# LayerNorm sums of a conv branch: bf16 matmuls over eight chunks, or f32 running sums on Pool and one f32 matmul

**Trace summary.** One profiled execution on the slowest core, in us unless ns is written; L12 is line 12 of the kernel. 1 busy time (PEld: TensorE's weight loads), 2 busy tenths in 40 slices (PEclk: granted clock), 3 DMA queues, 4 the chain that ended last, 5 costly groups with the idle time before them and its releaser, 6 DMA issues.

```text
span 1544.5 us, 24767 instructions; the slowest of 8 cores (1534.5 to 1544.5 us)
## 1 busy us (share of the span) xinstructions
PE 1489.7 (96%) x9180; PEld 784.5 (51%) x9180; DVE 548.4 (36%) x1134; ACT 328.9 (21%) x751; POOL 94.5 (6%) x94
## 2 busy tenths in 40 slices
PE   6999989898999899999999999999999999999997
PEld 3544545554444466644456654446664445665443
DVE  5622677675574722221122221122222112222116
ACT  4623222221544521100011110001110001111222
POOL 0100000000000000000000000000000000000360
PEclk9999999999999999999999999999999999999999
DMA  9896475565845246537533453346433543364336
GB/s 300 170 130 65 82 107 101 99 118 132 261 86 87 33 71 132 106 55 145 84 56 55 74 91 55 55 63 93 64 55 62 92 65 56 57 93 71 55 55 245
DMA packets 112293, 149.61 MB, mean 97 GB/s; under 512 B 4273, under 2 KB 92081, under 8 KB 109777
## 3 DMA queue, kind: packets, MB, share of 16 engines
q0 software_dynamic: 92432, 91.85, 41.0%
q1 hardware_dynamic: 19474, 55.65, 11.5%
q10 hardware_dynamic: 272, 0.52, 0.1%
HBM read 215.61 MB, written 15.99 MB: 150 GB/s over the span
## 4 chain that ended last, share of the span: by engine, by line
PE 90%; DVE 3%; DMA 3%; issue 2%; SPq 2%; ACT 1%; DVEq 0%; ACTq 0%
PE pb L617 32%; PE pb L634 32%; PE pb L600 7%; PE pb L390 6%; PE pb L432 4%; PE pb L444 4%; DMA xs<-xin 2%; SPq L1323 1%; DMA MT<-UT 1%; PE pb L470 1%; PE pb L373 1%; PE sc L373 0%; PE sc L470 0%; PE pb L508 0%; PE sc L488 0%
## 5 line engine op out<-in xcount | busy, mean ns | idle before, releaser
L617 PE MATMUL pb<-xT,W 128*128 128x384 bf16 x3072 | 500.2, 326 | 0.2 <-issue 0.2
L634 PE MATMUL pb<-W,AT 128*128 128x512 bf16 x2304 | 497.9, 379 | 0.0
L617 PEld LDWEIGHTS pb<-xT,W 128*128 128x128 bf16 x3072 | 300.4, 98 | 198.9 <-issue 0.4
L634 PEld LDWEIGHTS pb<-W,AT 128*128 128x128 bf16 x2304 | 225.4, 98 | 271.4
L859 ACT ACTIVATE rtmp<-pb 128x384 f32<-128x384 f32 x192 | 94.5, 492 | 774.4 <-PE pb L617 774.4
L1227 DVE TENSOR_TENSOR AT<-rtmp 128x384 bf16<-128x384 f32 x192 | 107.2, 558 | 391.5 <-ACT rtmp L859 391.5
L1238 DVE TENSOR_TENSOR h<-h,pb 128x512 f32<-128x512 f32 x144 | 99.0, 688 | 379.0 <-PE pb L634 379.0
L390 PE MATMUL pb<-W,xT 128*128 128x512 bf16 x416 | 95.7, 384 | 0.0
L432 PE MATMUL pb<-xT,W 128*128 128x384 bf16 (+1 forms) x384 | 73.1, 347 | 0.9 <-ACT QT L742 0.9
L700 ACT ACTIVATE sqscr<-h 128x512 bf16<-128x512 f32 x72 | 45.5, 632 | 120.1 <-DVE h L1238 89.1
L444 PE MATMUL pb<-xT,W 128*128 128x384 bf16 (+1 forms) x384 | 68.2, 331 | 0.0
(11 more groups left out here) (147 smaller groups left out, 829.8 us busy)
## 6 DMA issues: line engine op xcount, KB each, us to landing
W<-w_up POOLq DMA_DIRECT2D x16, 2048.0 KB, 17.5
W<-w_down POOLq DMA_DIRECT2D x16, 2048.0 KB, 15.6
MT<-UT SPq DMA_DIRECT2D x128, 104.0 KB, 2.6
xs<-xin SPq DMA_DIRECT2D x10, 1024.0 KB, 9.5
W<-w_in POOLq DMA_DIRECT2D x8, 1024.0 KB, 20.1
W<-w_out POOLq DMA_DIRECT2D x4, 2048.0 KB, 16.4
y<-h SPq DMA_DIRECT2D x8, 1024.0 KB, 4.5
h<-xin SPq DMA_DIRECT2D x3, 2304.0 KB, 16.0
```

The lines of the kernel that those rows point to most:

```text
L617: ins = e.matmul(PB[n % 4][:, 0:384], W[tile % 2][:, kc, fc * 128:(fc + 1) * 128], xT2[:, kc, tg * 384:(tg + 1) * 384], start=(kc == 0), s ...
L634: ins = e.matmul(PB[6 + k][:], AT[:, c, (b - 1) * 128:b * 128], W[tile % 2][:, c, :], start=(c == 0), stop=(c == 15))
```

**Old kernel.**

- time, median of 3: 1542.04 us (1541.52 to 1543.5)
- the profiled execution: 1546.14 us, its span 1544.5 us
- cores: 1534.5 to 1544.5 us, granted clock 0.987 to 0.991
- busy share: TensorE, its weight loads, VectorE, ScalarE, Pool: 96%, 51%, 36%, 21%, 6%
- chain that ended last: 90% TensorE, 3% VectorE, 3% DMA

**Task.**

```python
def conv_branch(u_hist, w_dw, b_dw, ln_g, ln_b):
    y = lax.conv_general_dilated(u_hist, w_dw[:, None, :], ...)      # causal, depthwise, width 31
    yf = (y + b_dw).astype(jnp.float32)
    mu = jnp.mean(yf, axis=-1, keepdims=True)                        # over 1024 channels
    var = jnp.mean(jnp.square(yf - mu), axis=-1, keepdims=True)
    yn = (yf - mu) * lax.rsqrt(var + LN_EPS) * ln_g + ln_b
    return jax.nn.silu(yn)

# the layer: xn = RMSNorm(h); q, k, v, a, b = split(xn @ w_in); u = a * sigmoid(b)
#            h = h + concat(attention(q, k, v), conv_branch(u)) @ w_out
#            h = h + relu(RMSNorm(h) @ w_up)**2 @ w_down;  final RMSNorm
```

**Modification.** Pool makes, after each conv chunk, a running f32 sum of yT and of its square over the chunks, per partition and token (ysum, ysqs; ysqt holds a chunk's square). Each of the six sums over partitions is then one matmul in f32, with a matrix of ones in f32. ScalarE's casts and squares go away. The matmuls stand behind other output tiles than before, Pool's weight loads stand elsewhere between its other instructions, and ScalarE takes mean and reciprocal deviation of each token group together.

```diff
-        onesf = alloc("onesf", [1, 128], F32)
+        onesf = alloc("onesf", [128, 128], F32)
...
-        yb = alloc("yb", [128, 8, 384], BF16, at=offs["xnb0"])
-        ysq = alloc("ysq", [128, 8, 384], BF16, at=offs["gbc"])
+
+        ysum = alloc("ysum", [128, 1152], F32, at=offs["ATc"] + 13312)
+        ysqs = alloc("ysqs", [128, 1152], F32, at=offs["xnb0"] + 8192)
+        ysqt = alloc("ysqt", [128, 384], F32, at=offs["xnb0"] + 12800)
...
-        LN_PE = {5 + 2 * j: (j // 2, j % 2) for j in range(6)}
-        LN_DVE = {9: [("v", 0, 0)], 12: [("v", 1, 0)], 16: [("v", 2, 0)]}
+        LN_PE = {i: (j // 2, j % 2) for j, i in enumerate((8, 9, 10, 11, 13, 14))}
+        LN_DVE = {11: [("v", 0, 0)], 13: [("v", 1, 0)], 16: [("v", 2, 0)]}
...
-            e.wait_ge(s_yb, 2 * tg + q + 1)
-            for c in range(8):
-                ins = e.matmul(PB[LB[tg][q]][:, 0:384], ones[:], (yb, ysq)[q][:, c, :], start=(c == 0), stop=(c == 7))
-            ins.then_inc(s_lm, 1)
+            e.wait_ge((s_ys, s_yq)[q], 22 + tg)
+            e.matmul(PB[LB[tg][q]][:, 0:384], onesf[:], (ysum, ysqs)[q][:, tg * 384:(tg + 1) * 384], start=True,
+                     stop=True).then_inc(s_lm, 1)
...
-        def act_ln(e, tg, q):
-            src = yT[:, :, tg * 384:(tg + 1) * 384]
-            if tg == 0:
-                e.wait_ge(s_y, 24)
-                if q == 1:
-                    e.wait_ge(d_m, 2048)
-            else:
-                e.wait_ge(s_lm, 2 * tg + q - 1)
-            if q == 0:
-                e.activation(out=yb[:], in_=src, func=AF.Copy).then_inc(s_yb, 1)
-            else:
-                e.activation(out=ysq[:], in_=src, func=AF.Square).then_inc(s_yb, 1)
-
...
-            act_ln(e, 0, 0)
-            act_ln(e, 0, 1)
-            act_ln(e, 1, 0)
-            act_mean(e, 0)
-            act_ln(e, 1, 1)
-            act_ln(e, 2, 0)
-            act_mean(e, 1)
-            act_ln(e, 2, 1)
-            act_mean(e, 2)
             for tg in range(3):
+                act_mean(e, tg)
                 act_rstd(e, tg)
...
+        def pool_ysum(e, c):
+            for tg in range(3):
+                n = 3 * c + tg
+                r = slice(tg * 384, (tg + 1) * 384)
+                if tg == 0:
+                    e.wait_ge(s_y, 3 * c + 3)
+                yv = yT[:, c, r]
+                if c == 0:
+                    e.tensor_copy(ysum[:, r], yv).then_inc(s_ys, 1)
+                    e.tensor_tensor(out=ysqs[:, r], in0=yv, in1=yv, op=ALU.mult).then_inc(s_yq, 1)
+                    continue
+                if c > 1 or tg > 0:
+                    e.wait_ge(s_yq, n)
+                e.tensor_tensor(out=ysqt[:], in0=yv, in1=yv, op=ALU.mult).then_inc(s_yt, 1)
+                e.wait_ge(s_ys, n - 2)
+                e.tensor_tensor(out=ysum[:, r], in0=ysum[:, r], in1=yv, op=ALU.add).then_inc(s_ys, 1)
+                e.wait_ge(s_yt, n - 2)
+                e.tensor_tensor(out=ysqs[:, r], in0=ysqs[:, r], in1=ysqt[:], op=ALU.add).then_inc(s_yq, 1)
+
...
             for c in range(2, 8):
                 pool_hist(e, c)
-                if c in (2, 4):
-                    pool_load_w(e, 5 + (c - 2) // 2)
-            for t in range(7, len(wtiles)):
+                if c % 2 == 0:
+                    pool_load_w(e, 4 + c // 2)
+                pool_ysum(e, c - 2)
+            pool_ysum(e, 6)
+            pool_load_w(e, 8)
+            pool_ysum(e, 7)
+            for t in range(9, len(wtiles)):
                 pool_load_w(e, t)
```

More of the change, by code:

```diff
@@ L232, in build_nc @@
         d_ncp = sem("d_ncp")
-        s_yb = sem("s_yb")
+        s_ys = sem("s_ys")
+        s_yt = sem("s_yt")
+        s_yq = sem("s_yq")
         s_lm = sem("s_lm")
@@ L641, in pe_program @@
             for q in range(4):
-                e.matmul(PB[q][:], onesf[:], grow[:, q * 512:(q + 1) * 512], start=True, stop=True).then_inc(s_gm, 1)
+                e.matmul(PB[q][:], onesf[0:1, :], grow[:, q * 512:(q + 1) * 512], start=True, stop=True).then_inc(s_gm, 1)
             e.wait_ge(s_ident, 1)
@@ L803, in act_silu @@
                 e.wait_ge(s_cm, 24)
+                e.wait_ge(s_lm, 6)
             e.activation(out=ATc[:, c, c0:c1], in_=yT[:, c, c0:c1], func=AF.Silu, scale=convp[:, c, 1:2],
@@ L1129, in dve_center @@
             e.wait_ge(s_mean, tg + 1)
-            e.wait_ge(s_yb, 2 * tg + 2)
+            e.wait_ge(s_yq, 22 + tg)
             e.tensor_tensor(out=yv, in0=yv, in1=mean[tg][:].unsqueeze(1).to_broadcast([128, 4, 384]),
@@ L1371, in sp_program @@
             e.wait_ge(s_lm, 6)
+            e.wait_ge(d_m, 2048)
             e.dma_start(out=gbc[:], in_=gains_d[1].partition_broadcast(128)).then_inc(d_gbc, 16)
```

**Effect.** About level: a run takes 0.38% more time than it did.

The changed kernel takes 1547.9 us (1547.09 at the least), against 1542.46 us for the kernel before in the same set of runs: a ratio of 1.0038, 95% interval 1.0026 to 1.005, or 5.4 us more. 1537.7 us were forecast.

A forecast was written before the change was run, and what follows sets the result against it. Where the change acts first, TensorE was taken as the bound; 3.5 us from the sums plus 1.5 from the later load minus 0.7 for the earlier one, about 4.3 us gained, gave 1537.7 us, range 1533 to 1544.

The forecast's parts named there:

- the sums: Output projection: six LayerNorm sums as f32 matmuls take 4.0 to 4.9 us instead of 7.96, 3 to 4 us less.
- Pool's time and the conv: In the conv: Pool's 69 operations take some 0.95 us each, end near 404 us before TensorE asks, and slow VectorE little.
- The strongest way to the slow side: Conv: Pool's arithmetic slows VectorE by a tenth, moved loads stall twice; 8 us lost, 1546 us; slower given 0.12.
- the size of the collision: Second projection tile's load leaves some 12 us later, freeing last chunk's shifted copies but meeting the residual's: 1.5 us gained.
- The other moved load: The load before the second projection tile's moves forward into the shift of chunk 5: 0.7 us charged as loss.

**Why the prediction was wrong.**

**The main cause.** The change made the kernel slower because Pool's new sums stand in the queue ahead of a weight load. That load of 2 MB, of weights for the output projection, went out 12 us later, together with the first 1.0 and 1.25 MB of the residual h, to which the output tiles are added; on the slowest core these landed after 16.9 and 26.5 us instead of 9.8 and 13.8 us, and TensorE, which could not go on until VectorE had added the first output tiles to the residual, stood still 8.8 us in the mean of eight cores. With that one load put back ahead of the sums, and nothing else, the kernel took 0.9982 of the time of before (0.9971 to 0.9992) instead of 1.0038. With the load alone held back in the kernel before, which has no sums on Pool, the same standstill came, 4.5 to 6.5 us on every core, and the MLP began 5.3 us later. With the load behind all of Pool's sums, after the residual, TensorE did not wait for the residual at all, though Pool's arithmetic was the same; the tile that needs the load then waited 8.57 us for it.

**Right: the sums.** Six f32 sums were put at 4.0 to 4.9 us and took 3.9 us (0.65 us each) against 7.96 us for the bf16 ones. The Trainium skill, page "FP8 and Floating Point Precision", section "TensorE Precision Notes", says that true f32 takes four passes through the array; this trace agrees, with 0.65 us for one f32 sum of 384 columns against 1.30 us for eight bf16 matmuls of as many, which makes 0.163 us for each bf16 pass and four times that for the f32 sum. With the load put back, the MLP began 4.4 us sooner than before (3.3 us with both moved loads put back), which is the size of this term.

**Right in kind: Pool's time and the conv.** Pool's operations were put at 0.95 us each and took 0.82 to 1.23 us in the mean of a group. They were to end near 404 us, and did with the load put back; in the changed kernel they ended near 407 us, before TensorE, late by then, asked for the sums. The conv stage ended within 1 us of before (367.8 against 366.8 us in the mean), less than the cores differ among themselves. The strongest way to the slow side that I named, Pool's arithmetic slowing VectorE, did not happen in a size that counts: with all of that arithmetic in place and the load back, the kernel was faster than before.

**Wrong: the size of the collision.** The prediction saw that the load would leave 12 us later and free the shifted copies of the last chunk, DMAs for which TensorE waited ahead of the last conv, and even that it "now meets the residual's". It put the net at 1.5 us gained, and this is the step that failed. Measured, the freeing was worth 1.9 us (the last conv ended at 387.9 instead of 389.8 us in the mean of the cores), and the meeting cost a wait of 8.8 us. The load went out ahead of and beside a transfer with a harder deadline, and that deadline was not worked out: in the kernel before, the first residual part landed 9.8 us after its issue at about 380.5 us, that is near 390.3 us, and VectorE's first residual add came at 392.4 us. There were 2 us of slack, and with the load beside it that part took 5.7 us longer in the mean of the cores. The freeing itself used up the slack: with the last conv sooner, VectorE stood ready for that add at 387.8 us on the slowest core of the changed kernel, 8.3 us after the issue of the residual, so that even the 9.8 us of before would have been too long. The other moved load, charged 0.7 us, showed no cost: the MLP began at 525.6 us with that load left in its new place and at 526.7 us with it put back too.

**What the wait brought with it.** In the windows view the stretch of 390 to 394 us of the changed kernel has no TensorE work; the next, 394 to 398 us, has a granted clock of 0.50, the lower of the two levels (1.2 GHz). The columns are the stretch, its length, busy us and counts of TensorE, its weight loads, VectorE, ScalarE and Pool, the granted clock, the DMA share and GB/s:

```profile
390.00:394.00 4.00, 0.00 (x0) 0.00 (x0) 0.00 (x0) 0.00 (x0) 0.00 (x0) 1.00 1.06 216
394.00:398.00 4.00, 0.68 (x2) 0.29 (x3) 1.51 (x3) 0.00 (x0) 0.00 (x0) 0.50 1.04 190
```

The 32 matmuls behind the wait took 8.77 us; 16 at the full clock took 3.62 us in the kernel before, twice that is 7.24 us, so some 1.5 us came on top of the wait. The kernel before has the same loss in another place: on four of its cores the last conv, after a wait of 2.1 to 3.6 us for the shifted copies, took 5.6 to 7.0 us, at a granted clock of 0.57 to 0.82 in the stretch of 386 to 390 us; in the changed kernel, where that wait is all but gone, it took 4.1 us on all eight. That is part of the 1.9 us.

**The account,** in means of the eight cores. The last conv ended 1.9 us sooner. From its end to the first MLP matmul the kernel before took 140.2 us and the kernel with the load put back 136.0 us; these 4.3 us are the sums. The changed kernel took 147.0 us, 11.0 us more than with the load put back: 8.8 us of them are the wait for the residual, and of the other 2.3 us the lower clock behind it explains a part. Together, 11.0 less 4.3 less 1.9, the MLP began 4.8 us later, against 5.4 us measured at the end.

**What Pool's arithmetic cost.** Between 140 and 366 us, in the conv, all waits of TensorE add up to 16.0 us in the mean of the cores, before and in the changed kernel alike. One of them grew, the wait of the attention's score matmuls for ScalarE's exponentials. In the mean of the cores it is 0.3 to 0.4 us in the two kernels without sums on Pool and 1.3 to 1.4 us in all four with them. So some 1 us is what the arithmetic costs there. The end of the conv cannot confirm so little: with the load put back the last transposes began at 367.0 us, before at 366.8 us, and the cores scatter by more.

**Not settled.** How the load slows the residual. On the slowest cores the DMA engines were busy throughout 382 to 398 us in both kernels (share 0.98 to 1.10), but moved 169 to 216 GB/s in the changed kernel and 282 to 374 GB/s before. The runs show that the two transfers must not meet, not why the meeting costs so much.

**What to carry to other kernels.**

New instructions in a queue that also issues DMAs move the DMAs behind them, here by 12 us. Before costing the arithmetic, list those DMAs, and for each one the transfers that it will newly overlap and the slack of the instruction that waits for them: here the slack was 2 us before the change and none after it, and the moved load cost 9.3 us (the MLP's start with and without it put back), twice what the arithmetic gained. If compute has to go into such a queue, place it behind the loads that can already start.

**What the runs showed of the hardware.**

Pool's arithmetic does hold up VectorE, but only some instructions. In the conv, 200 to 365 us, by groups (busy us, mean ns), first of the kernel before, then of the changed one:

```profile
L1043 DVE TENSOR_REDUCE mx<-sc 128x4 f32<-128x512 f32 x29 | 20.1, 692 | 3.0
L1052 DVE TENSOR_TENSOR dlt<-negm,nsnk 128x4 f32<-128x4 f32 x29 | 4.8, 164 | 5.4 <-DVE negm L1047 5.4
L1047 DVE SCALAR_TENSOR_TENSOR negm<-mx,nsnk 128x4 f32<-128x4 f32 x29 | 4.7, 162 | 5.4 <-DVE mx L1043 5.4
```

```profile
L1026 DVE TENSOR_REDUCE mx<-sc 128x4 f32<-128x512 f32 x29 | 20.1, 692 | 3.0
L1035 DVE TENSOR_TENSOR dlt<-negm,nsnk 128x4 f32<-128x4 f32 x29 | 10.9, 377 | 5.4 <-DVE negm L1030 5.4
L1030 DVE SCALAR_TENSOR_TENSOR negm<-mx,nsnk 128x4 f32<-128x4 f32 x29 | 6.5, 223 | 5.4 <-DVE mx L1026 5.4
```

The reduction that reads PSUM keeps 692 ns. The subtraction of four elements (dlt), both operands in SBUF, goes from 164 to 377 ns in the mean. Most of them keep 164 ns, and single ones take 0.78 us: one ran from 233.19 to 233.97 us, while a Pool addition ran from 232.96 to 233.94 us. In the kernel before with the load alone held back, without sums on Pool, the mean stays 164 ns. The Trainium skill, page "SBUF — State Buffer", section "SBUF: two separate sides", says that a VectorE instruction with two SBUF inputs and a GpSimd instruction that reads SBUF take a shared port pair as an exclusive lock: whichever starts first holds it for its whole length, and the other blocks. These rows agree with it. The prediction had argued that VectorE is hardly slowed from its residual add, which kept 687 ns while Pool multiplied; one operand of that add lies in PSUM, so it could not show this. It cost little here: no engine waited for the subtraction, and the other operation in these rows (negm), which ScalarE's exponential waits for, grew by 61 ns in the mean.
